# A convolution block's layer norm taken by token block, and one modulation vector formed during the MLP

### Which function is being tuned?

```python
mod = silu(c) @ w_mod + b_mod                       # six vectors of 1024
sh1, s1, g1, sh2, s2, g2 = split(mod, 6)
hl = rms_norm(x, norm1_g) * (1 + s1) + sh1
u = hl @ w_pw1 + b_pw1                              # 1024 -> 2048
a, gate = split(u, 2)
u = dwconv(a * sigmoid(gate), w_dw) + b_dw          # 31 taps, segments of 64 tokens
u = silu(layer_norm(u, ln_g, ln_b))
x = x + g1 * (u @ w_pw2 + b_pw2)                    # 1024 -> 1024
m = rms_norm(x, norm2_g) * (1 + s2) + sh2
x = x + g2 * (square(relu(m @ w1)) @ w2)            # 1024 -> 4096 -> 1024
```

### Which lines change?

The fifth modulation vector (g2) is no longer made by matrix products ahead of the MLP: its four units move in the stream behind the MLP's units, one for each of the first four chunks, VectorE makes it by dot products there, and it goes through DRAM to all partitions as g1 does. The layer norm, the SiLU, and the high and low parts of its result are made for block 0 first and then for block 1. On TensorE the last gated products, the wave products, the transposes and the first half of the second projection are interleaved by block; quarters 4 to 7 move into that projection. Its second half is made by `closing_pair`, which finishes block 0 before block 1, and the transposes of block 0's MLP input stand ahead of its last products. The residual, norm, scaling and splitting of the MLP's input are made by block, on ScalarE and VectorE by halves. The MLP's first chunk is made token by token instead of channel by channel, and its hidden values are transposed by TensorE in the next chunk. The core of the diff:

```diff
--- before.py
+++ after.py
 
-DOTS = {(0, 0), (0, 1), (0, 2), (0, 3), (2, 0), (2, 1), (2, 2), (2, 3), (4, 2), (3, 2), (4, 3), (3, 3)}
...
@@ -130,10 +130,11 @@
         mod(4, i)
         mod(3, i)
     add("w1", 0, [4, 4], MLP_CHUNK)
-    mod(5, 0, 1, 2, 3)
     for j in range(MLP_CHUNKS + 1):
         if 0 < j < MLP_CHUNKS:
             add("w1", j, [4, 4], MLP_CHUNK)
+        if 0 < j <= GROUPS:
+            mod(5, j - 1)
         if j:
             add("w2", j - 1, [2, 2], D)
...
@@ -529,6 +530,14 @@
 
                     sp.wait_ge(S["cn_done"], 4 * layer)
                 row(lora_gain[:], f"lora{layer}", "in_lora")
+
+            def gate_row(g, dst):
+
+                sp.wait_ge(S["gate_done"], g + 1)
+                sp.dma_start(gate_dram[g].rearrange("(p j) -> p j", p=P), one["gate"][:, g * KT:(g + 1) * KT]).then_inc(S["gate_dma"], 16)
+                sp.wait_ge(S["wave_ps"], CHUNKS)
...
-            def pair_of(i, func, scale, bias_, full, high):
+
+            def pair_of(b, i):
+
+                sl = slice(b * P, (b + 1) * P)
+                act.wait_ge(S["xcT_ps"], 2 * b + i // 2 + 1)
                 for f in (2 * i, 2 * i + 1):
-                    nc.scalar.activation(sq[:, f, :].rearrange("p (b m) -> p b m", b=NB), transposed(f), func, scale=scale[:, f:f + 1],
-                                         bias=bias_[:, f:f + 1]).then_inc(S[full], 1)
-                act.wait_ge(S[full], 2 * (i + 1))
+                    nc.scalar.activation(normed[b][:, f, :], ps[:, 4 + 2 * b + f // 4, (f % 4) * P:(f % 4 + 1) * P], ACT.Silu,
+                                         scale=vec[:, V_LNG + f:V_LNG + f + 1], bias=vec[:, V_LNB + f:V_LNB + f + 1]).then_inc(S["silu_done"], 1)
+                act.wait_ge(S["silu_done"], KT * b + 2 * (i + 1))
                 pair = slice(2 * i, 2 * i + 2)
-                nc.scalar.activation(xh[:, pair, :], sq[:, pair, :], ACT.Copy).then_inc(S[high], 1)
-
-            act.wait_ge(S["xcT_ps"], NB)
+                nc.scalar.activation(xh[:, pair, sl], normed[b][:, pair, :], ACT.Copy).then_inc(S["yh_done"], 1)
+
             act.wait_ge(S["used"], last_of(("pw1", 1))["s"] + 1)
             for i in range(KT // 2):
-                pair_of(i, ACT.Silu, vec[:, V_LNG:V_LNG + KT], vec[:, V_LNB:V_LNB + KT], "silu_done", "yh_done")
-                if i < 2:
-                    quarter_copy(6 + i)
+                pair_of(0, i)
             feed(units_of("pw2")[2], 0)
+            act.wait_ge(S["ln_shift"], 1)
+            nc.scalar.activation(xs[:, 1, :], ps[:, 2:4, :].rearrange("p a c -> p (a c)"), ACT.Identity, scale=ln_rstd[:, 1:2],
+                                 bias=ln_off).then_inc(S["xc_ready1"], 1)
+            pair_of(1, 0)
+            act.wait_ge(S["yl_done"], KT // 2)
+            quarter_copy(4)
+            for i in range(1, KT // 2):
+                pair_of(1, i)
             feed(units_of("pw2")[3], 0)
+            for m in (5, 6, 7):
+                quarter_copy(m)
             feed(units_of("w1", 0)[0], 0)
+
+            def mid_squares(b):
+
+                for c in range(2):
+                    if c == 0:
+                        act.wait_ge(S["res_step"], 3 * b + 2)
+                    else:
+                        act.wait_ge(S["h_ready"], hval(1, b))
+                    cs = slice(c * CHUNK, (c + 1) * CHUNK)
+                    nc.scalar.activation(xs[:, b, cs], h[:, b, cs], ACT.Square, scale=D ** -0.5,
+                                         accum_out=half_ss[:, 2 * b + c:2 * b + c + 1]).then_inc(S["sumsq"], 1)
+
+            def mid_high(b):
+
+                act.wait_ge(S["midT_ps"], b + 1)
+                if b == 0:
+                    act.wait_ge(S["used"], last_of("pw2")["s"] + 1)
+                    act.wait_ge(S["scale_done"], 2 * GROUPS)
+                    act.wait_ge(S["shift_done"], 2 * GROUPS)
+                sl = slice(b * P, (b + 1) * P)
+                for i in range(KT // 2):
+                    pair = slice(2 * i, 2 * i + 2)
+                    if i < 2:
+                        for f in (2 * i, 2 * i + 1):
+                            nc.scalar.activation(full[:, f, sl], ps[:, 4 + 2 * b, f * P:(f + 1) * P], ACT.Identity, scale=in_scale[:, KT + f:KT + f + 1],
+                                                 bias=in_shift[:, KT + f:KT + f + 1]).then_inc(S["mid_own"], 1)
+                        act.wait_ge(S["mid_own"], 4 * b + 2 * (i + 1))
+                    else:
+                        act.wait_ge(S["mid_full"], 4 * b + 2 * (i - 1))
+                    nc.scalar.activation(xh[:, pair, sl], full[:, pair, sl], ACT.Copy).then_inc(S["mid_hi"], 1)
+
+            mid_squares(0)
             feed(units_of("w1", 0)[1], 0)
-            squares(1, 0)
-            quarter_copy(8)
-            squares(1, 1)
-            row_copy(0, gate2)
-            quarter_copy(9)
-            row_copy(1, gate2)
-            quarter_copy(10)
-            act.wait_ge(S["midT_ps"], NB)
-            act.wait_ge(S["used"], last_of("pw2")["s"] + 1)
-            act.wait_ge(S["scale_done"], 2 * GROUPS)
-            act.wait_ge(S["shift_done"], 2 * GROUPS)
-            for i in range(KT // 2):
-                pair_of(i, ACT.Identity, in_scale[:, KT:], in_shift[:, KT:], "mid_done", "mid_hi")
-                if i == 0:
-                    row_copy(2, gate2)
-                if i == 1:
-                    quarter_copy(11)
-            row_copy(3, gate2)
+            mid_high(0)
+            mid_squares(1)
+            mid_high(1)
             for j in range(MLP_CHUNKS):
                 feed(last_of("w1", j))
-                product(act, "w1", j)
...
             dots(2, 3)
-            at = dotted(2, 0)
-            dve.wait_ge(S["dot_done"], dotted(2, 3) + 2)
-            nc.vector.tensor_tensor(one["gate"], dot[:, at:at + KT], vec[:, V_GATE:V_GATE + KT], ALU.add).then_inc(S["gate_done"], 1)
+            def gate_column(g):
+
+                v = (2, 5)[g]
+                at = dotted(v, 0)
+                dve.wait_ge(S["dot_done"], dotted(v, 3) + 2)
+                cols = slice(g * KT, (g + 1) * KT)
...
+            gate_column(0)
...
             gated(1, 0)
             feed(units_of("pw2")[1], 0)
-            gated(1, 1)
-            filtered(1, 0, 1, 2, 3)
+            filtered(1, 0, 1)
             statistics(1, 0)
             variance(0)
+            dve.wait_ge(S["ln_rstd"], 1)
+            nc.vector.tensor_scalar(xs[:, 0, :], ps[:, 0:2, :].rearrange("p a c -> p (a c)"), ln_mv[:, 0, 0:1], ln_rstd[:, 0:1],
+                                    ALU.subtract, ALU.mult).then_inc(S["xc_ready0"], 1)
+            gated(1, 1)
+
+            def low_pair(b, i):
+
+                pair, sl = slice(2 * i, 2 * i + 2), slice(b * P, (b + 1) * P)
+                dve.wait_ge(S["yh_done"], 4 * b + i + 1)
+                nc.vector.tensor_tensor(xl[:, pair, sl], normed[b][:, pair, :], xh[:, pair, sl].bitcast(F32), ALU.subtract).then_inc(S["yl_done"], 1)
+
+            filtered(1, 2, 3)
+            for i in range(KT // 2):
+                low_pair(0, i)
             statistics(1, 1)
             variance(1)
-            dve.wait_ge(S["ln_rstd"], 1)
-            nc.vector.scalar_tensor_tensor(out=ln_off, in0=ln_mv[:, 0, 0:1], scalar=-1.0, in1=ln_rstd[:, 0:1], op0=ALU.mult,
+            dve.wait_ge(S["ln_rstd"], 2)
+            nc.vector.scalar_tensor_tensor(out=ln_off, in0=ln_mv[:, 1, 0:1], scalar=-1.0, in1=ln_rstd[:, 1:2], op0=ALU.mult,
                                            op1=ALU.mult).then_inc(S["ln_shift"], 1)
-            dve.wait_ge(S["ln_rstd"], 2)
-            nc.vector.tensor_scalar(xs[:, 1, :], ps[:, 2:4, :].rearrange("p a c -> p (a c)"), ln_mv[:, 1, 0:1], ln_rstd[:, 1:2],
-                                    ALU.subtract, ALU.mult).then_inc(S["xc_ready1"], 1)
-            scale_columns(4)
-            shift_columns(4)
-
-            def low_pair(i, high, low):
-                pair = slice(2 * i, 2 * i + 2)
-                dve.wait_ge(S[high], i + 1)
-                nc.vector.tensor_tensor(xl[:, pair, :], sq[:, pair, :], xh[:, pair, :].bitcast(F32), ALU.subtract).then_inc(S[low], 1)
-
+            feed(units_of("pw2")[2], 0)
             for i in range(KT // 2):
-                low_pair(i, "yh_done", "yl_done")
+                low_pair(1, i)
                 if i < 2:
                     dots(4, 2, i)
-            scale_columns(5)
-            shift_columns(5)
-            feed(units_of("pw2")[2], 0)
-            dots(3, 2)
+                else:
+                    dots(3, 2, i - 2)
             feed(units_of("pw2")[3], 0)
             dots(4, 3)
             dots(3, 3)
-            for g in (6, 7):
+            for g in (4, 5, 6, 7):
                 scale_columns(g)
                 shift_columns(g)
             feed(units_of("w1", 0)[0], 0)
...
+            def mid_residual(b, c):
+
+                at = 2 * b + c
+                if at < 3:
+                    dve.wait_ge(S["pw2_ps"], at + 1)
+                else:
```

(255 more changed lines are left out.)

80 lines of the change are left out of this document (34 added, 46 removed).

### What does the profiler show before the change?

One profiled execution on the slowest core, in us unless ns is written; L12 is line 12 of the kernel. 1 busy time (PEld: TensorE's weight loads), 2 busy tenths in 40 slices (PEclk: granted clock), 3 DMA queues, 4 the chain that ended last, 5 costly groups with the idle time before them and its releaser, 6 DMA issues.

```text
span 1023.8 us, 13497 instructions
## 1 busy us (share of the span) xinstructions
PE 992.0 (97%) x5626; PEld 837.5 (82%) x5626; DVE 618.1 (60%) x748; ACT 503.9 (49%) x628; POOL 25.0 (2%) x47
## 2 busy tenths in 40 slices
PE   8999899999998999999999999999999999999996
PEld 6665689999987999878888888889987788888885
DVE  5786935444448649865455455664895654545465
ACT  4445365455454547644444444653664644443453
POOL 0000000000000000010000000100000100000010
PEclk9999899999999999999999999999999999999999
DMA  9987886654525443245555456435323555555531
GB/s 334 415 307 278 331 349 234 205 200 165 198 70 193 176 152 130 71 165 206 203 170 203 170 200 221 158 133 201 124 83 125 195 206 170 200 186 185 199 110 41
DMA packets 30934, 196.07 MB, mean 192 GB/s; under 512 B 3731, under 2 KB 5832, under 8 KB 9880
## 3 DMA queue, kind: packets, MB, share of 16 engines
q1 hardware_dynamic: 30874, 195.22, 52.6%
HBM read 194.14 MB, written 2.04 MB: 192 GB/s over the span
## 4 chain that ended last, share of the span: by engine, by line
PE 80%; DVE 12%; issue 3%; ACT 3%; DMA 2%; POOL 0%; SPq 0%; DVEq 0%; POOLq 0%; ACTq 0%
PE ps L1652 56%; PE ps L2007 9%; PE ps L2063 5%; DVE lo L1068 3%; ACT hi L612 1%; DMA scratch<-stream 1%; PE ps L1757 1%; PE ps L2311 1%; PE ps L2193 1%; PE ps L2147 1%; DVE scratch L1444 1%; DMA h<-x 1%; DVE scratch L1510 1%; DVE scratch L1461 1%; PE ps L2214 0%
## 5 line engine op out<-in xcount | busy, mean ns | idle before, releaser
L1068 DVE TENSOR_TENSOR lo<-raw,hi 128x2048 fp32r<-128x2048 f32 (+5 forms) x140 | 310.3, 2219 | 232.1 <-ACT hi L612 232.1
L612 ACT ACTIVATE hi<-raw 128x2048 fp32r<-128x2048 f32 (+4 forms) x140 | 263.8, 1888 | 143.1 <-PE ps L1652 110.1
L1652 PE MATMUL ps<-hi,xh 128*128 128x512 f32 (+2 forms) x704 | 275.1, 391 | 10.0 <-DVE xl L1109 4.4
L1652 PE MATMUL ps<-lo,xh 128*128 128x512 f32 (+2 forms) x704 | 269.2, 382 | 0.0
L1652 PE MATMUL ps<-hi,xl 128*128 128x512 f32 (+2 forms) x704 | 268.9, 382 | 0.0
L1652 PEld LDWEIGHTS ps<-hi,xh 128*128 128x128 f32 x704 | 132.2, 188 | 45.0 <-issue 11.1
L1652 PEld LDWEIGHTS ps<-lo,xh 128*128 128x128 f32 x704 | 132.1, 188 | 25.1
L1652 PEld LDWEIGHTS ps<-hi,xl 128*128 128x128 f32 x704 | 132.4, 188 | 22.6
L1652 PE MATMUL ps<-hi,gh 128*128 128x512 f32 (+2 forms) x328 | 125.2, 382 | 0.0
L1652 PE MATMUL ps<-lo,gh 128*128 128x512 f32 (+2 forms) x328 | 124.6, 380 | 0.0
L1652 PE MATMUL ps<-hi,gl 128*128 128x512 f32 (+2 forms) x328 | 124.5, 380 | 0.0
(11 more groups left out here) (257 smaller groups left out, 1062.8 us busy)
## 6 DMA issues: line engine op xcount, KB each, us to landing
raw<-stream SPq DMA_DIRECT2D x142, 1024.0 KB, 4.8
scratch<-stream SPq DMA_DIRECT2D x22, 1024.0 KB, 8.9
raw<-stream SPq DMA_DIRECT2D x4, 1020.0 KB, 5.0
raw<-stream SPq DMA_DIRECT2D x4, 896.0 KB, 4.9
raw<-stream SPq DMA_DIRECT2D x2, 864.0 KB, 4.5
raw<-stream SPq DMA_DIRECT2D x2, 768.0 KB, 5.1
raw<-stream SPq DMA_DIRECT2D x2, 680.0 KB, 5.1
h<-x SPq DMA_DIRECT2D x2, 512.0 KB, 5.3
```

The costliest lines, as they stand in the source:

```text
L612: nc.scalar.activation(hi[:, u["s"] % SPLIT_SLOTS, 0:n], raw_of(u, n), ACT.Copy).then_inc(S["hi_done"], 1)
L1068: nc.vector.tensor_tensor(lo[:, slot, first:n], raw_of(u, n)[:, first:n], hi[:, slot, first:n].bitcast(F32), ALU.subtract).then_inc(S["lo_ ...
L1652: ins = nc.tensor.matmul(out, l, r, start=start and i == 0, stop=stop and i == 2, skip_group_check=skip)
```

### How fast was the old version?

| what | before |
|---|---|
| time, median of 3 runs (lowest to highest) | 1025.73 us (1024.15 to 1026.26) |
| profiled execution: time, span | 1025.7 us, 1023.8 us |
| TensorE busy | 992.0 us, 97% |
| VectorE busy | 618.1 us, 60% |
| ScalarE busy | 503.9 us, 49% |
| chain that ended last | TensorE 80%, VectorE 12%, ScalarE 3%, issue 3%, DMA 2% |
| mean granted TensorE clock | 0.993 |
| HBM read | 194.14 MB, 192 GB/s |

### What was expected?

TensorE was taken to bound the kernel where the change acts. From 1025.7 us, minus 6 for the gap before the MLP and its remainder, plus 1 for the first stretch, came 1020.7; predicted 1020.5 us, range 1013.5 to 1026.5.

### Faster or slower?

The edit cost 3.1% of the run time.

The changed kernel took 1057.09 us (median of 4 runs, 1054.89 to 1058.53) against 1024.94 us for the kernel before on the same chip (1023.47 to 1026.26). The ratio is 1.0312, with a 95% interval of 1.0286 to 1.0338: slower by 32 us.

What follows compares the result with a forecast made beforehand.

Steps and rivals of the forecast that it cites:

- the MLP is bound by TensorE, so that dots put there are free: In the MLP, TensorE sets the pace; the fifth modulation's products become VectorE dots there, with no cost charged.
- splitting the layer norm by block costs 1 us in the first stretch: Gated projection's last product to second projection's first, 82.4 to 96.3 us: splitting the norm by block was charged 1 us.
- two waits of 2 us less 1.6 us of idle to win: First stretch: block 0's chain leaves TensorE waiting some 2 us twice; only 1.6 us of idle can be won.
- The way it named for ending slower: Held-back modulation units free slots later, starving the second projection's closing half by 7 us or more: 1028 us; slower 0.15.
- the gap between the second projection and the MLP, with its remainder in the MLP's first chunk, shrinks by 6 us: Second projection's last product to MLP's first, 120.1 to 135.2 us, plus remainder: falls from about 16 us to 10.
- waits of 3, 2.5 and 2 us: TensorE waits: 3 us at the first transposes, 2.5 for block 0's high and low parts, 2 for block 1's.
- 11.3 us leave (3.9, 2.1, 2.3 and 3.0): Leaving the second stretch: fifth modulation's matrix products, 3.9 and 2.1 us, a 2.3 us DMA wait, row sums 3.0.
- 8.5 come: Added: eight transposes of the first hidden chunk, about 1 us, and waits of 3, 2.5 and 2 us.
- the bias products: Leaving the second stretch with the fifth modulation's row sums: a bias product each, given no size.
- the norm stands behind a 2.3 us low part: VectorE's block 0 norm follows the second MLP unit's low part, 2.3 us, itself after ScalarE's high part of 1.9.
- the matrix products and row sums of the fifth modulation leave the stretch: Between second projection and MLP: they become VectorE dots in the MLP; four megabytes leave a stretch with DMA share 1.01.

### Why was the prediction wrong?

The forecast was a gain of 5 us, to 1020.5 us and at most 1026.5; the kernel took 1057.09 against 1024.94. The main cause is program order on TensorE and VectorE. TensorE's waits from 60 to 300 us grew from 5.1 to 31.7 us, and after the change all of them are for VectorE. Two things made VectorE late. The products and dots of three modulation vectors were put later in the program orders, and until they are done their units hold slots of the six-slot ring of weight loads, so that later loads wait. And VectorE, which takes its instructions in order, reached urgent low parts, sums and norms only behind work that was not urgent. Changing the order, with nothing taken from the work but one wait of TensorE ahead of the last column sums that was not needed, brought the kernel from 1057.1 to 1032.9 us, 24.2 of the 32 us. With the MLP's dots one chunk earlier it took 1047.3 us; with quarters 4 to 7 ahead of the second projection and that wait gone besides, 1039.4; with block 0's norm ahead of a low part as well, 1035.4; and with five more dots ahead of low parts, 1032.9. The last two steps are clear in the traces, but their sizes are uncertain, since the intervals overlap.

- That the MLP is bound by TensorE, so that dots put there are free: this step failed. It put the dots at nothing, and from the MLP's second chunk to its end TensorE took 10.5 us longer. The forecast went by which engine sets the pace and not by how long a unit that waits for its dots keeps its slot. In the trace one such slot was given back at 197.5 us, the load behind it was issued at once, and TensorE waited 2.1 us for the low part of that unit; three chunks have such a wait. With the dots one chunk earlier and nothing else changed the kernel took 1047.3 us: 9.8 us of the loss, with the dots still there.
- That splitting the layer norm by block costs 1 us in the first stretch: this is the term that was off by most. From the gated projection's third unit up to the closing half of the second projection the changed kernel took 19.2 us longer (56.2 us for 37.0). Even the forecast's own figures, two waits of 2 us less 1.6 us of idle to win, come to 2.4 us and not to 1. The forecast charged the chain of one block and treated VectorE's other work as if it could stand aside. The way it named for ending slower, held-back modulation units whose late slots starve the dots and low parts, was right in kind (a load issued at 105.2 instead of 91.5, and VectorE idle for it 6.1 us instead of 3.9), but was priced at 7 us or more, for a time of 1028 us, and at 15 in 100. With quarters 4 to 7 alone put back ahead of the second projection the kernel took 1053.1 us, 4.0 less; with one wait ahead of the last column sums alone taken away it took 1052.5 us in a single run, 4.6 less.
- That the gap between the second projection and the MLP, with its remainder in the MLP's first chunk, shrinks by 6 us, with waits of 3, 2.5 and 2 us: from the start of the closing half to the MLP's first product 3.4 us were won, but the MLP's first chunk then took 6.4 us longer, so 3.0 us were lost. The 6 us do not follow from the terms listed: 11.3 us leave (3.9, 2.1, 2.3 and 3.0) and 8.5 come, which is 2.8, the bias products aside, for which no number was given. The three waits were 3.8, 3.2 and 3.0 us, so they were sized a quarter too small; what was left out is that the products between the first two of them ran at half the clock, 0.50 from 143.4 to 151.0 us, and those of the first chunk at 0.79 on the mean, where the kernel before had 1.00. The forecast had seen that the norm stands behind a 2.3 us low part and took it as given; putting the norm first on top of the moves of dots, quarters and wait took 4.1 us off.
- That the matrix products and row sums of the fifth modulation leave the stretch: right, they did, and the DMA share there fell from 1.01 to 0.74. That the 3.4 us won come from their removal is argued and not shown.

About 7 us over the kernel before remain after all the moves (1032.9 us). In the trace of that kernel the closing half still starts 7.1 us later than before the change (116.1 us for 109.0), with waits of 3.3, 1.3 and 0.8 us in block 0's and block 1's chain of gating, normalising and splitting ahead of it. The stretch from there to the MLP's first product then wins 8.8 us (17.4 for 26.2), and the MLP's first chunk loses 7.3 (19.6 for 12.3). That chunk has the two waits of 3.2 and 3.0 us for the low parts of the MLP's input, which stayed the same through all these moves, and a granted clock of 0.74. The rest of the MLP costs 1.7. That the block split itself is the price of what remains is argued from these waits and not shown: no run undoes it alone.

The Trainium skill says, in "TensorE: Matmul & The Clock Gate", section "Architectural detail: the array is 16× 32×32, not 1× 128×128", that ScalarE and VectorE take their queue strictly first in, first out. The traces agree: with dots and quarters moved and the sums' wait gone, a norm whose last input was ready at 128.2 us ran only at 131.2, behind a low part of 2.3 us for which VectorE had first stood idle, and putting the norm first shortened TensorE's wait for it from 7.1 to 4.1 us.

### What carries over to other kernels?

In a ring of slots filled by one queue of loads, a transfer costs its slot from its landing to its last use: use the unit as soon as it lands, or, once the ring is full, the loads behind it wait, even when the engine that uses it is only 60% busy. When one block is brought forward on the bottleneck engine, go through the program orders of the engines that feed it and move what is not urgent behind what that block needs; the busy share says nothing about this. Then price an added wait with the slower clock that can follow it.

### What was not expected of the hardware?

A wait of about 2 us could be enough to be followed by products at half the clock, and was not always. Windows of the kernel after: from 143.4 us, behind and between waits of 3.8 and 3.2 us; behind the 2.07 us wait that ended at 206.8; a stretch later; and behind the 1.99 us wait that ended at 259.2.

```profile
143.40:151.00 7.60, 4.50 (x14) 3.40 (x14) 3.44 (x9) 2.94 (x9) 0.00 (x0) 0.50 0.36 139
...
206.70:210.00 3.30, 3.23 (x8) 2.58 (x9) 2.29 (x1) 2.31 (x5) 0.00 (x0) 0.50 1.08 427
...
212.00:219.00 7.00, 7.00 (x33) 5.79 (x32) 4.58 (x2) 3.81 (x2) 0.00 (x0) 1.00 0.50 211
...
259.19:262.50 3.31, 3.31 (x15) 2.73 (x16) 2.29 (x1) 3.08 (x6) 0.00 (x0) 1.00 1.02 423
```

Behind the wait at 206.8 the granted clock is 0.50, that is 1.2 of 2.4 GHz, for 3.3 us, and from 212 us on it is 1.00. The MLP's second products of a chunk took 12.5 us behind that wait (206.8 to 219.3) where they took 10.9 without one (182.1 to 193.0), so the wait of 2.1 us cost 3.7. Behind the wait of 1.99 us the clock was 1.00 at once and the products took 11.0 us, so that wait cost 2.1. What decides between the two is not shown here. In the stretch from 128.2 to 169.7 us the clock was 0.72 and 0.79, against 0.87 and 1.00 in the same stages before.

The Trainium skill, "TensorE: Matmul & The Clock Gate", section "What's actually happening", gives these two levels, the lower one for an engine that has been idle; the trace agrees on the levels, 0.50 and 1.00.
